# A hybrid mixer layer on eight cores: the transposes of row blocks, u and y go from TensorE to DMAs

### Which function is being tuned?

```python
# x (32, 2048, 1024) float32, mem (32, 256, 1024) float32
h = rmsnorm(x, g_pre)
proj = h @ w_in                                  # (..., 2048)
val, gate = proj[..., :1024], proj[..., 1024:]
u_pool, u_ssm, q = val[..., :384], val[..., 384:768], val[..., 768:]
y_pool = pool_mixer(u_pool, w_pool, pool_scale)  # causal window means minus identity, group maps
y_ssm = s5_mixer(u_ssm, ...)                     # diagonal state space, gelu, then a GLU with w_glu
y_att = memory_attention(q, mem, g_mem, w_kv)    # 4 heads into 256 memory tokens
y = concatenate([y_pool, y_ssm, y_att], -1) * silu(gate)
return x + rmsnorm(y @ w_out, g_post)
```

### Which lines change?

Five things are changed.

- For the tiles after the first, row blocks go from `hb` to `hT` by a transposing DMA on SyncE's queue (`turn_h`) in place of transposes on TensorE and copies on ScalarE. u and y go from `Um` to `Ug` in the same way in all tiles (`turn_u`, `turn_y`); y is stored in `Um` in another order for that.
- The last two gate chunks are computed by halves (`last_gates`): first the lower 512 rows of both, then the upper ones. The turns of blocks 0 to 3 wait for the lower halves alone.
- Row blocks 1 and 5 of a tile use a fourth row buffer, in the memory of the exponentiated scores `PT`, free after the second attention gating.
- The loads of the next tile's blocks stand elsewhere in SyncE's queue: block 0 after the stores, 1 to 3 after the turn of y's second part, 4 and 5 after that of its third, 6 and 7 between turns.
- GpSimd's powers for the next tile's first blocks, now four, stand ahead of the last pool gating.

```diff
-        xn = [sb(f"xn{k}", 1028, F32) for k in range(3)]
+        xbuf, xprev, free = {}, {}, [0, 1, 2]
+        held = [None] * 4
+        for f in fronts:
+            k = 3 if f[0] == "x" and f[1] > 0 and f[2] in (1, 5) else free.pop(0)
+            if k < 3:
+                free.append(k)
+            xbuf[f], xprev[f], held[k] = k, held[k], f
...
             def load_front(front):
+                k = xbuf[front]
+                if xprev[front]:
+                    e.wait_ge(fr_h.sem, fr_h.at(*xprev[front]))
+                if k == 3 and j == 1:
+                    e.wait_ge(att_g.sem, att_g.at(n - 1, 1))
...
+            def turn_h(n, j):
+                k = fpos["x", n, j] % 2
+                e.wait_ge(fr_h.sem, fr_h.at("x", n, j))
+                if j == 0:
+                    e.wait_ge(hT_low.sem, hT_low.at(n - 1))
+                elif j == 4:
+                    e.wait_ge(gmm.sem, gmm.at(n - 1, 7))
+                e.dma_start(out=hT.v([[1024, 8], [1, 128]], off=j * 128), in_=hb[k].v([[128, 8], [1, 128]]),
+                            transpose=True).then_inc(hT_dma[k].sem, 16)
+
+            def turn_u(n, c):
+                e.wait_ge(um_cp.sem, um_cp.at(n, 7))
+                if n > 0:
+                    e.wait_ge(glu_mm.sem, glu_mm.at(n - 1, 5))
+                e.dma_start(out=Ug[c].v([[128, 8], [1, 128]]), in_=Um.v([[128, 8], [1, 128]], off=c * 1024),
+                            transpose=True).then_inc(ug_dma[c].sem, 16)
+
+            def turn_y(n, c):
+                e.wait_ge(gelu.sem, gelu.at(n, c))
+                e.dma_start(out=Ug[c].v([[128, 8], [1, 128]]), in_=Um.v([[128, 8], [1, 128]], off=c * 1024),
+                            transpose=True).then_inc(yg_dma[c].sem, 16)
...
+            for n in range(N):
+                new = n + 1 < N and tiles[n + 1][1] == 0
+                if n > 0:
+                    for j in range(8):
+                        turn_h(n, j)
+                        if 2 <= j < 4:
+                            load_front(("x", n, j + 4))
+                    for c in range(3):
+                        turn_u(n, c)
+                    if new:
+                        for j in range(2):
+                            load_front(("m", tiles[n + 1][0], j))
+                    for j in range(8):
+                        store(n - 1, j)
                 if n + 1 < N:
-                    q0 = fpos["x", n, 7] + 1
-                    for f in fronts[q0:q0 + 3]:
-                        load_front(f)
-                for j in range(8):
-                    store(n - 1, j)
+                    load_front(("x", n + 1, 0))
+                turn_y(n, 0)
+                turn_y(n, 1)
+                if n + 1 < N:
+                    for j in range(1, 4):
+                        load_front(("x", n + 1, j))
+                turn_y(n, 2)
+                if n + 1 < N:
+                    for j in range(4, 6):
+                        load_front(("x", n + 1, j))
...
             def h_scale(front):
                 if q >= 2:
-                    e.wait_ge(fr_t.sem, fr_t.at(*fronts[q - 2]))
+                    kind, n, _ = fronts[q - 2]
+                    if kind == "x" and n > 0:
+                        e.wait_ge(hT_dma[q % 2].sem, hT_dma[q % 2].at(*fronts[q - 2]))
...
                 pool_gate(n, 1)
+                if n + 1 < N:
+                    for j in range(4):
+                        front_rstd(("x", n + 1, j))
                 pool_gate(n, 2)
                 if n + 1 < N:
                     halo_move(n)
-                    for j in range(3):
-                        front_rstd(("x", n + 1, j))
...
+            def last_gates(n):
+                for h in range(2):
+                    gate_half(n, 6, h)
+                    gate_half(n, 7, h)
...
                 for j in range(8):
-                    transposes(("x", n, j))
-                    if j >= 1:
-                        if j <= 6:
-                            glu(n - 1, j - 1)
-                        u_block(n, j - 1)
-                u_block(n, 7)
+                    if j < 6:
+                        glu(n - 1, j)
+                    u_block(n, j)
                 q_chunk(n, 0)
-                u_transpose(n, 0)
-                u_transpose(n, 1)
                 q_chunk(n, 1)
-                u_transpose(n, 2)
                 state_in(n, 0)
...
-                gate_chunk(n, 6)
-                y_transpose(n, 2)
-                gate_chunk(n, 7)
+                last_gates(n)
```

More of the change, by code:

```diff
@@ L115, in build_nc @@
         Gt = sb("Gt", 8 * 1024, BF16)
-        PT_t = raw("PT", 1024, F32)
-        PT = Area(PT_t[:].bitcast(BF16))
-        attg = Area(PT_t[:])
+        PT_t = raw("PT", 1028, F32)
+        PT = Area(PT_t[:, 0:1024].bitcast(BF16))
+        attg = Area(PT_t[:, 0:1024])
+        xn.append(Area(PT_t[:]))
         yaT = sb("yaT", 2 * 1024, BF16)
         ld = sb("ld", 512, F32)
-        st_in = sb("st_in", 12, F32)
+        st_in = sb("st_in", 16, F32)
         st_out = sb("st_out", 8, F32)
@@ L237, in build_nc @@
         wo_scaled = sig("wo_scaled", range(3))
-        x_ld = [sig(f"x{k}_ld", [f for q, f in enumerate(fronts) if q % 3 == k], 16) for k in range(3)]
+        x_ld = [sig(f"x{k}_ld", [f for f in fronts if xbuf[f] == k], 16) for k in range(4)]
         fr_sq = sig("front_sq", fronts)
-        eps_col = sig("eps_column", range(3))
+        eps_col = sig("eps_column", range(4))
         fr_r = sig("front_rstd", fronts)
         fr_h = sig("front_h", fronts)
-        fr_t = sig("front_transposed", fronts)
-        hT_cp = sig("hT_copied", [(n, j) for n in tn for j in range(8)])
+        fr_t = sig("front_transposed", [f for f in fronts if f[0] == "m" or f[1] == 0])
+        hT_cp = sig("hT_copied", [(0, j) for j in range(8)])
+        hT_dma = [sig(f"hT_turned{k}", [f for q, f in enumerate(fronts) if q % 2 == k and f[0] == "x" and f[1] > 0], 16)
+                  for k in range(2)]
         memT_cp = sig("memT_copied", [(b, j) for b in range(NB) for j in range(2)])
@@ L251, in build_nc @@
         um_cp = sig("u_copied", [(n, j) for n in tn for j in range(8)])
-        utr = sig("u_transposed", [(n, c) for n in tn for c in range(3)])
-        ug_cp = sig("ug_copied", [(n, c) for n in tn for c in range(3)])
+        ug_dma = [sig(f"u{c}_turned", tn, 16) for c in range(3)]
         qmm = sig("q_matmul", [(n, a) for n in tn for a in range(2)])
@@ L272, in build_nc @@
         gelu = sig("y_gelu", [(n, c) for n in tn for c in range(3)])
-        ytr = sig("y_transposed", [(n, c) for n in tn for c in range(3)])
-        yg_cp = sig("yg_copied", [(n, c) for n in tn for c in range(3)])
+        yg_dma = [sig(f"y{c}_turned", tn, 16) for c in range(3)]
         glu_mm = sig("glu_matmul", [(n, u) for n in tn for u in range(6)])
@@ L308, in load_front @@
             def load_front(front):
-                q = fpos[front]
                 kind, n, j = front
-                if q >= 3:
-                    e.wait_ge(fr_h.sem, fr_h.at(*fronts[q - 3]))
+                k = xbuf[front]
[3 more added lines that the diff above has]
+                    e.wait_ge(att_g.sem, att_g.at(n - 1, 1))
                 src = rows(x_d, n, j) if kind == "x" else mem_d[n, j * 128:(j + 1) * 128, :]
-                e.dma_start(out=xn[q % 3].v([[1, 1024]]), in_=src).then_inc(x_ld[q % 3].sem, 16)
+                e.dma_start(out=xn[k].v([[1, 1024]]), in_=src).then_inc(x_ld[k].sem, 16)
             def store(n, j):
@@ L333, in sync_program @@
             load(gpost, gpost_d.partition_broadcast(128), gpost_ld)
-            for f in fronts[8:13]:
+            for f in fronts[8:10]:
                 load_front(f)
-            for n in range(1, N):
-                q0 = fpos["x", n, 0] if tiles[n][1] else fpos["m", tiles[n][0], 0]
-                for f in fronts[q0 + 3:fpos["x", n, 7] + 1]:
-                    load_front(f)
-                if n + 1 < N:
-                    q0 = fpos["x", n, 7] + 1
-                    for f in fronts[q0:q0 + 3]:
-                        load_front(f)
-                for j in range(8):
-                    store(n - 1, j)
+            for c in range(3):
+                turn_u(0, c)
+            for n in range(N):
[5 more added lines that the diff above has]
+                            load_front(("x", n, j + 4))
+                    for c in range(3):
+                        turn_u(n, c)
[4 more added lines that the diff above has]
+                        store(n - 1, j)
+                if n + 1 < N:
+                    load_front(("x", n + 1, 0))
[8 more added lines that the diff above has]
+                        load_front(("x", n + 1, j))
             for j in range(8):
@@ L367, in square @@
                 kind, n, j = front
-                e.wait_ge(x_ld[q % 3].sem, x_ld[q % 3].at(*front))
+                k = xbuf[front]
+                e.wait_ge(x_ld[k].sem, x_ld[k].at(*front))
                 if q > 0:
```

(96 more changed lines are left out.)

37 lines of the change are left out of this document (6 added, 31 removed).

### What does the profiler show before the change?

The page is one execution under the profiler, slowest core; times in us unless marked ns, Lnnn a source line. Parts: engine busy times, 40 slices in busy tenths (PEclk is TensorE's granted clock), DMA queues, the critical chain, the costliest instruction groups (busy, mean ns, idle before and its releaser), DMA issues.

```text
span 1109.1 us, 18257 instructions; the slowest of 8 cores (1101.5 to 1109.1 us)
## 1 busy us (share of the span) xinstructions
PE 967.9 (87%) x6056; PEld 492.6 (44%) x6056; DVE 782.3 (71%) x998; ACT 667.9 (60%) x979; POOL 337.3 (30%) x335
## 2 busy tenths in 40 slices
PE   2676689898999999999999998999999998999982
PEld 1553334443545344534554344534554444434431
DVE  4867639749975798568964996579955896499611
ACT  4833368667566665677486756676567647575431
POOL 2660104411243116302441125311640144113611
PEclk9687879899999999999999999999999999999997
DMA  7871510409413660438231841368042813084058
GB/s 209 238 152 40 76 22 1 133 23 210 130 58 96 148 157 1 153 77 178 88 113 40 184 121 59 94 130 213 1 153 57 196 52 95 1 189 116 0 103 201
DMA packets 34908, 119.51 MB, mean 108 GB/s; under 512 B 4160, under 2 KB 5888, under 8 KB 34816
## 3 DMA queue, kind: packets, MB, share of 16 engines
q0 software_dynamic: 11952, 37.30, 20.9%
q1 hardware_dynamic: 20560, 72.65, 18.9%
q10 hardware_dynamic: 2304, 8.39, 2.8%
HBM read 88.50 MB, written 33.55 MB: 110 GB/s over the span
## 4 chain that ended last, share of the span: by engine, by line
PE 37%; DVE 34%; issue 14%; ACT 6%; DMA 5%; POOL 1%; DVEq 1%; ACTq 0%; POOLq 0%; SPq 0%
PE ps_all L1291 12%; PE ps_all L1270 7%; DVE SA L816 6%; PE ps_all L1284 5%; PE ps_all L1466 5%; DVE late L768 4%; DVE late L816 4%; DVE late L665 3%; DVE late L782 2%; DVE late L795 2%; PE ps_all L1259 2%; DVE late L783 2%; DMA late<-x 2%; DVE yaT L805 2%; ACT hb L435 2%
## 5 line engine op out<-in xcount | busy, mean ns | idle before, releaser
L1291 PE MATMUL ps_all<-hT,wi 128*128 128x512 bf16 x1664 | 377.0, 382 | 13.6 <-DVE late L795 6.9
L1466 PE MATMUL ps_all<-late,Gt 128*128 128x512 bf16 x1024 | 245.0, 384 | 23.6 <-DVE late L795 20.1
L1291 PEld LDWEIGHTS ps_all<-hT,wi 128*128 128x128 bf16 x1664 | 159.1, 98 | 201.4 <-issue 23.3
L1088 POOL DMA_DIRECT2D late<-x x64 | 54.7, 854 | 380.9 <-DVE late L795 375.4
L1466 PEld LDWEIGHTS ps_all<-late,Gt 128*128 128x128 bf16 x1024 | 93.8, 98 | 151.8 <-issue 53.4
L795 DVE SCALAR_TENSOR_TENSOR late<-ps_all,st_out,gpost 128x1024 f32<-128x1024 f32 x64 | 82.2, 1284 | 76.2 <-ACT st_out L442 51.7
L711 DVE TENSOR_SCALAR hb<-xn,st_in 128x1024 bf16<-128x1024 f32 x72 | 74.3, 1035 | 63.8 <-POOL st_in L1076 62.0
L1270 PE MATMUL ps_all<-wi,hT 128*128 128x384 bf16 x512 | 96.6, 335 | 5.0 <-DVE Um L716 3.1
L417 ACT ACTIVATE PT<-ps_all 128x1024 bf16<-128x1024 f32 x64 | 65.5, 1023 | 53.5 <-PE ps_all L1399 53.4
L816 DVE TENSOR_TENSOR_SCAN SA<-Up 96x1040 f32<-96x1040 bf16 (+1 forms) x32 | 93.1, 2910 | 0.5
L386 ACT ACTIVATE hT<-ps_all 128x1024 bf16<-128x1024 bf16 x64 | 65.5, 1024 | 44.8 <-PE ps_all L1259 44.3
(11 more groups left out here) (145 smaller groups left out, 1457.5 us busy)
## 6 DMA issues: line engine op xcount, KB each, us to landing
xn<-x SPq DMA_DIRECT2D x64, 512.0 KB, 4.3
late<-x POOLq DMA_DIRECT2D x64, 512.0 KB, 6.3
out<-late SPq DMA_DIRECT2D x64, 512.0 KB, 4.1
Gt<-w_in ACTq DMA_DIRECT2D x16, 512.0 KB, 5.6
xn<-mem SPq DMA_DIRECT2D x8, 512.0 KB, 4.1
late<-w_out POOLq DMA_DIRECT2D x8, 256.0 KB, 10.5
wkv<-w_kv POOLq DMA_DIRECT2D x8, 128.0 KB, 5.6
wg<-w_glu POOLq DMA_DIRECT2D x3, 192.0 KB, 3.8
```

The costliest lines, as they stand in the source:

```text
L1291: ins = e.matmul(bank.v([[1, 512]], off=512 * h), lhsT=wi.v([[1, 128]], off=dc * 2048 + col), rhs=hT.v([[1, 512]], off=dc * 1024 + 512 * h ...
L1466: ins = e.matmul(bank.v([[1, 512]], off=512 * h), lhsT=Gt.v([[1, 128]], off=c * 1024 + j * 128), rhs=wo.v([[1, 512]], off=c * 1024 + 512 * ...
```

### How long did it take before?

| | before |
|---|---|
| time, median of 3 runs | 1113.35 us (1111.35 to 1113.53) |
| the profiled execution's own time | 1110.8 us |
| its span, slowest core (1) | 1109.1 us |
| spans of the eight cores | 1101.5 to 1109.1 us |
| TensorE (PE) matmuls busy | 967.9 us, 87% |
| VectorE (DVE) busy | 782.3 us, 71% |
| ScalarE (ACT) busy | 667.9 us, 60% |
| GpSimd (POOL) busy | 337.3 us, 30% |
| chain that ended last | PE 37%, DVE 34%, issue 14%, ACT 6%, DMA 5% |

### What was predicted before the run?

TensorE and the first row block were taken to set the front stretch; of at most 64 us gain, u, half of y and a little at the start kept 7 x 2.6 = 18 us, so 1095 us, range 1055 to 1150 us.

### What happened to the run time?

New time over old: 1.0152, so slower.

The changed kernel takes 1128.7 us (median of 4 runs, 1128.34 to 1131.32); the kernel before took 1112.35 us beside it. The ratio is 1.0152, with a 95% interval of 1.0131 to 1.0173: slower by about 16 us, where 18 us less was predicted.

The account below looks back on a forecast made before the run.

Parts of the forecast that it names:

- A little at the start: Start of the front stretch: hardly moves, a small unsized gain counted within some 2.6 us a tile.
- The first turn behind two row loads: SyncE's queue, front stretch's start: the first turn replaces a transpose and eviction of under 2 us by over 4 us.
- The front stretch hardly shortens: Between gate matmuls and first state matmul: a block every 2.5 us with two hb buffers, against 2.6 us before.
- Turned u saves 2.0 us a tile: u's 24 transposes leave TensorE at 0.082 us each, the turns covered by the q matmuls: 2.0 us a tile.
- half of the y transposes are saved: y's 24 transposes a tile: perhaps half their time is kept, since VectorE's window sums run beside the gates.
- A turn as dear as a 512 KB load, 4.3 us: Row-block turns: half the bytes in smaller pieces, estimated to land in about the 4.3 us of a row load.
- The forecast way to a slower kernel: Front stretch: turns of 7 us, a block every 3.9 us, 10 us longer; 4 us saved elsewhere, 1155 us in all.
- 64 us as the bound of the gain: TensorE, seven later tiles: 112 transposes of 0.082 us leave each, 9.2 us a tile, near 1050 us at best.
- the 18 us of the prediction's sum: Seven later tiles: u transposes, perhaps half of y's and a little at the start, some 2.6 us each.

### Why was the prediction wrong?

The main cause: after the change the next tile's row blocks reach the transposing DMAs (the turns) too late, through two waits in a row, of which either alone is enough to lose some 1.5%. First, ScalarE works in order and stands still at the square of block 1, because that block's load goes into the score memory and starts only after the second attention gating; the SiLU of the sixth gate chunk behind the squares, and with it TensorE's last gate chunks, wait. Second, once that wait is taken away, the first turn stands behind two 512 KB row loads in SyncE's queue. With the squares moved behind the SiLU alone the ratio to the kernel before stayed at 1.0156, with the loads moved behind the first two turns alone at 1.0143, with both moves it fell to 0.9901 (0.9865 to 0.9938); the change itself is at 1.0152.

- **"A little at the start" is gained, and the rest of the tile is unchanged: wrong, and this is the step that failed.** The sum added savings in the front stretch, in the u transposes and in the y transposes, and took the gate stretch as no longer than before. It put the wait of TensorE for a gate SiLU at nothing, without a reason. The gate stretch grew from 30.4 to 36.0 us a tile, since TensorE waited 40.6 us in all for gate SiLUs (3.9 before). The prediction read which engine each row names but didn't follow the new load order through ScalarE's program: four squares ahead of a SiLU that TensorE needs, one of them on a row that couldn't start to load before 562.79 us in one tile, after a gating that ended at 562.72 us.
- **The first turn behind two row loads: right as a mechanism, but mostly hidden.** In that tile of the changed kernel the loads are issued at 576.84 and 577.45 us while the first turn waits for the gates until 581.60 us, so they cost nothing there. In the first front stretch with turned rows they weren't hidden: TensorE waited 9.55 us for the first turn, and that stretch grew from 26.7 to 35.3 us. With the squares moved behind the SiLU the same order cost 5.8 us from issue to use, and moving the loads behind the turns as well took the front stretch from 31.9 to 27.4 us.
- **The front stretch hardly shortens: right.** It went from 25.7 to 24.6 us in the later tiles; while the GLU matmuls lie between the blocks, blocks came 2.6 us apart in that tile (586.82, 589.41, 592.01 us), as TensorE's 1.29 and 1.30 us of work in the chain for each allow. The two `hb` buffers, each free only when its turn has landed, do not bind there.
- **Turned u saves 2.0 us a tile, and half of the y transposes are saved: in part.** The middle stretch, with u's turns and part of y's, got 1.5 us shorter, and 2.0 us in a kernel with the row blocks put back on TensorE. The gate stretch, where two of y's three turns stand, was 30.4 us there, as before.
- **A turn as dear as a 512 KB load, 4.3 us: too dear.** A turn landed after 3.2 us in the median (3.2 to 3.6 us with squares or loads moved; 4.3 us only without the fourth row buffer, where a load stands between the first turns). The forecast way to a slower kernel, turns of 7 us and blocks 3.9 us apart, is not what happened, though the sign came out its way. The Trainium skill, "Advanced Engine Details and Errata", section "X-Bar Transpose (TRN2)", says that transposing DMAs are as fast as regular ones; the trace does not speak against it, with 3.2 us for 256 KB beside 5.2 us for 512 KB.
- **64 us as the bound of the gain: never near.** The three groups of transposes fell from 47.2 + 14.6 + 14.1 = 75.9 to 12.4 us of busy time, 63.5 us, but TensorE's busy time fell by 30.1 us alone. The busy times of the groups overlap: in the kernel before, the work behind a row of eight transposes starts 0.45 us after them (448.59 to 449.04 us), so that a transpose holds TensorE for 0.056 us and not 0.082, and the bound is nearer 7 x 112 x 0.056 = 44 us. And the gate and q matmuls grew from 377.0 to 392.5 us, in part at a lower granted clock after the new waits (0.51 for the 4.9 us behind one of them). Even with both moves TensorE waited 39.1 us for turned rows, and the gain was 1%.

With the row blocks put back on TensorE and u and y still turned by DMAs, the mean span over cores 4 to 7 was 1086.5 us, where it was 1104.4 us before and 1094.1 us with both moves. So the turned row blocks, with their buffer, loads and half chunks, cost some 8 us even with both waits mended. Without them 17.9 us are gained, by u, y and the early powers, which the runs do not part. That this is the 18 us of the prediction's sum is in part luck: its terms for u and y use 0.082 us a transpose, and y's doesn't show in the gate stretch.

### What carries over to other kernels?

When a step moves from an engine to a DMA, follow the new chain through every in-order program that it crosses, not just its own price: a load that must wait for a buffer stalls whatever stands behind its consumer on the consumer's engine, here a SiLU that TensorE needed. Two such waits in a row can hide each other, so that mending either changes nothing; look at where the wait moved before giving the theory up. And put the short transfer that is waited for ahead of the long ones that are not.

### What did the runs show of the hardware?

A transposing DMA from one SBUF tile to another takes 1.22 us of SyncE's queue for 128 x 1024 bf16, where a 512 KB load into `xn` takes 0.38 us (medians), and lands after 3.2 us in the median, in a kernel that moves 109,817 more packets (144,725 - 34,908). The 512 KB loads into `xn` landed after 5.2 us in that kernel, 4.3 us before. Behind two 512 KB loads issued 0.5 and 1.8 us earlier a turn's block was used after 5.8 us.

In one tile of the changed kernel a wait of TensorE cost more than its length. The gate chunks around the 5.12 us wait for the sixth gate's SiLU, in the kernel after (length, busy time and instructions of each engine, granted clock, DMA):

```profile
572.00:577.80 5.80, 0.82 (x4) 0.20 (x2) 1.85 (x3) 5.74 (x6) 4.84 (x4) 0.85 0.20 45
578.00:582.90 4.90, 4.90 (x12) 1.66 (x13) 0.00 (x0) 0.00 (x0) 0.00 (x0) 0.51 0.61 216
583.00:586.00 3.00, 3.00 (x16) 1.35 (x15) 0.75 (x1) 1.24 (x2) 0.00 (x0) 1.00 0.86 159
```

and the same place in the kernel before, after 0.39 us of wait, where 16 matmuls took 3.61 us:

```profile
563.50:567.00 3.50, 3.50 (x17) 1.49 (x18) 0.95 (x2) 1.64 (x2) 3.49 (x5) 1.00 0.00 0
```

TensorE idled for most of 5.8 us, and for the next 4.9 us the granted clock was 0.51, the lower of the two levels (1.2 GHz): 12 matmuls where about twice as many fit at 1.00. The 24 matmuls took 7.75 us, against 24 x 3.61 / 16 = 5.4 us at the rate of before: 2.3 us on top of the 5.12 us waited.
